# Differential attention with the values as the stationary operand, for two query tiles at a time

**Profiler page.** How to read it: one execution, slowest core, us unless ns; L and a number is a source line. 1 busy time by engine, 2 the same in 40 slices (tenths; PEclk the granted TensorE clock), 3 DMA queues, 4 the chain that set the end, 5 groups by cost and what they waited for, 6 DMA issues and landing times.

```text
span 929.4 us, 16620 instructions
## 1 busy us (share of the span) xinstructions
PE 906.1 (97%) x6648; PEld 832.4 (90%) x6648; DVE 473.8 (51%) x1099; ACT 362.4 (39%) x878; POOL 117.0 (13%) x210
## 2 busy tenths in 40 slices
PE   5999999999999999999999999999999999999996
PEld 4799999989999999999899989988998999998884
DVE  5623477741217776244564455446538775751223
ACT  6655444431335454134443344334435332420110
POOL 2001133310002332000000000000000002530000
PEclk9999999999999999999999999999999999999999
DMA  8021013122110213151132201221114235731222
GB/s 279 15 60 46 24 52 88 48 75 73 46 46 24 78 31 94 53 196 31 40 140 75 76 1 47 75 76 47 47 47 156 77 94 162 232 134 45 91 91 79
DMA packets 85903, 74.11 MB, mean 80 GB/s; under 512 B 4730, under 2 KB 78148, under 8 KB 85572
## 3 DMA queue, kind: packets, MB, share of 16 engines
q1 hardware_dynamic: 85828, 73.06, 25.8%
HBM read 53.32 MB, written 19.73 MB: 79 GB/s over the span
## 4 chain that ended last, share of the span: by engine, by line
PE 94%; DVE 2%; issue 1%; ACT 1%; DMA 1%; POOL 0%; SPq 0%; DVEq 0%; POOLq 0%; ACTq 0%
PE proj_bank L1423 20%; PE proj_bank L1425 19%; PE proj_bank L1424 19%; PE score_banks L1423 5%; PE score_banks L1425 5%; PE score_banks L1424 5%; PE turn_bank L1683 4%; PE score_banks L1650 4%; PE turn_bank L1667 2%; PE turn_bank L1539 1%; PE turn_bank L1598 1%; PE score_banks L1583 1%; PE turn_bank L1601 1%; DVE branch_out L1285 1%; PE score_banks L1449 1%
## 5 line engine op out<-in xcount | busy, mean ns | idle before, releaser
L1423 PE MATMUL proj_bank<-x_hi,w_hi 128*128 128x352 f32 x1032 | 342.7, 332 | 0.0
L1425 PE MATMUL proj_bank<-x_hi,w_lo 128*128 128x352 f32 x1032 | 332.2, 322 | 0.0
L1424 PE MATMUL proj_bank<-x_lo,w_hi 128*128 128x352 f32 x1032 | 331.3, 321 | 0.0
L1423 PEld LDWEIGHTS proj_bank<-x_hi,w_hi 128*128 128x128 f32 x1032 | 194.1, 188 | 2.2 <-issue 0.4
L1424 PEld LDWEIGHTS proj_bank<-x_lo,w_hi 128*128 128x128 f32 x1032 | 194.7, 189 | 0.0
L1425 PEld LDWEIGHTS proj_bank<-x_hi,w_lo 128*128 128x128 f32 x1032 | 193.7, 188 | 0.0
L629 DVE TENSOR_TENSOR w_lo<-w_raw,w_hi 128x1024 fp32r<-128x1024 f32 x49 | 59.9, 1222 | 65.0 <-ACT w_hi L625 65.0
L997 ACT ACTIVATE probs<-score_banks,softmax_stats 128x128 f32<-128x128 f32 (+8 forms) x72 | 51.2, 712 | 77.3 <-DVE softmax_stats L1339 61.7
L1050 POOL TENSOR_TENSOR decays<-log_decay 128x128 f32<-128x128 f32 (+1 forms) x122 | 47.5, 423 | 151.3 <-ACT log_decay L934 151.3
L1065 POOL TENSOR_TENSOR stats<-stats,minus_half 128x1 f32<-128x1 f32 (+1 forms) x36 | 19.7, 547 | 367.4 <-DVE stats L1372 367.4
L1336 DVE TENSOR_REDUCE softmax_stats<-score_banks 128x1 f32<-128x128 f32 (+8 forms) x72 | 51.6, 717 | 18.5 <-PE score_banks L1654 18.3
(11 more groups left out here) (193 smaller groups left out, 1419.4 us busy)
## 6 DMA issues: line engine op xcount, KB each, us to landing
w_raw<-in_w_in SPq DMA_DIRECT2D x44, 512.0 KB, 4.6
merge_tanh_scratch<-feature_stage SPq DMA_DIRECT2D x16, 528.0 KB, 3.1
feature_stage<-merge_tanh_scratch SPq DMA_DIRECT2D x10, 528.0 KB, 3.8
x_rows<-in_x_prompt SPq DMA_DIRECT2D x8, 512.0 KB, 6.0
w_raw<-in_w_out SPq DMA_DIRECT2D x8, 512.0 KB, 4.3
branch_out<-in_x_prompt SPq DMA_DIRECT2D x8, 512.0 KB, 3.6
out<-branch_out SPq DMA_DIRECT2D x8, 512.0 KB, 2.6
tokens_stage<-merge_tanh_scratch SPq DMA_DIRECT2D x6, 528.0 KB, 3.7
```

The lines of the kernel that those rows point to most:

```text
L1423: nc.tensor.matmul(out, wh, xh, start=first, stop=False)
L1424: nc.tensor.matmul(out, wh, xl, start=False, stop=False)
L1425: return nc.tensor.matmul(out, wl, xh, start=False, stop=last)
```

**Starting point.**

- median of 3 runs: 931.6 us (931.3 to 932.33)
- the profiled execution's own time: 931.17 us
- span of its profile: 929.4 us
- busy TensorE matmul / weight load: 906.1 us (97%) / 832.4 us (90%)
- busy VectorE / ScalarE / GpSimd: 473.8 / 362.4 / 117.0 us
- granted TensorE clock, mean: 0.998 of full speed
- share of the chain that ended last, on TensorE: 94%
- of it `aV` (L1683) / scores (L1650) / `aX` (L1667): 4% / 4% / 2%

**Reference program.**

```python
def diff_attend(q, k, v, lam, mask):
    s = jnp.einsum('bqhmd,bkhmd->bhmqk', q, k).astype(jnp.float32) * (DA_DK ** -0.5)
    if mask is not None:
        s = jnp.where(mask, s, -jnp.inf)
    p = jax.nn.softmax(s, axis=-1)
    a = p[:, :, 0] - lam * p[:, :, 1]
    return jnp.einsum('bhqk,bkhv->bqhv', a.astype(v.dtype), v)
...
    # merge_branches
    oa = rmsnorm(oa.astype(x.dtype), da_norm_g) * (1.0 - lam_init)
    oa = oa.reshape(bsz, t, DA_WIDTH) * jax.nn.silu(da_gate)
    ob = rmsnorm(ob.astype(x.dtype), gla_norm_g).reshape(bsz, t, GLA_VW) * jax.nn.silu(gla_gate)
    g_a, g_b = jnp.split(jax.nn.sigmoid(merge_logits), 2, axis=-1)
    mixed = g_a * (oa @ w_branch_a) + g_b * (ob @ w_branch_b)
    return x + mixed @ w_out
```

**Change tried.** The product `aV` is done once for two neighbouring query tiles (a pair; the sample tile stays alone and keeps its form). The values are now the stationary operand, and the turned probabilities of both tiles are the moving one, 256 columns wide; the key tile that only the second tile of the pair sees has 128 columns. The result has the value features on the partitions. ScalarE copies it out of PSUM (`OT`), and a new stage `aB` turns it back with two transposes, one for each tile. The scaling, the norm and the output transposes are done for a pair at a time (`NPAIR` is 5 for a head). There is now one buffer of turned probabilities (`AT`) with the width of two tiles, where there were two of one tile. In steps without an `aV` the stage `aX` stands behind the first unit. The waits on these stages elsewhere now count pairs.

```diff
+NPAIR = TT // 2 + 1
...
+def tile_pair(g):
+
+    return list(range(2 * g, min(2 * g + 2, NTT)))
+
+
+def ends_pair(i):
+
+    return i % 2 == 1 or i == TT
...
         now, one, two, three = (at_step(s - n) for n in range(4))
         if now:
             stages.append(("aS",) + now)
-        if three:
-            stages.append(("aN",) + three)
-        if two:
-            stages.append(("aV",) + two)
+        values = (two[0], two[1] // 2) if two and ends_pair(two[1]) else None
+        normed = (three[0], three[1] // 2) if three and ends_pair(three[1]) else None
+        turned = values if values and values[1] < NPAIR - 1 else None
+        if normed:
+            stages.append(("aN",) + normed)
+        if values:
+            stages.append(("aV",) + values)
+        later_turn = []
         if one:
-            stages.append(("aX",) + one + (0,))
-        middle = []
+            (stages if values else later_turn).append(("aX",) + one + (0,))
+        middle = later_turn[:1] if one and not values else []
         if one and len(groups(len(key_tiles(one[1])))) == 2:
             middle.append(("aX",) + one + (1,))
         if now:
             middle.append(("aC",) + now)
+        if turned:
+            middle.append(("aB",) + turned)
         for n, u in enumerate(units):
             unit(*u)
             stages.extend(middle)
@@ -255,13 +272,14 @@
                     stages.append(("cload", now[0] + 1))
         stages.extend(more)
         stages.extend(middle)
-        if three:
-            stages.append(("aO",) + three)
-        if two:
-            stages.append(("aQ",) + two)
+        if normed:
+            stages.append(("aO",) + normed)
+        if values:
+            stages.append(("aQ",) + values)
 
     def load(s):
-        return sum(w * len(key_tiles((s - n) % NTT)) for n, w in ((0, 2), (1, 1), (2, 2)))
+        i = (s - 2) % NTT
+        return sum(w * len(key_tiles((s - n) % NTT)) for n, w in ((0, 2), (1, 1))) + 2 * len(key_tiles(i)) * ends_pair(i)
 
...
-                AT=[al(f"probsT{s}", [P, TT, P]) for s in range(2)],
-                OS=al("da_out", [P, DV]), OC=al("da_out_scaled", [P, DV]), ONA=al("da_out_normed", [P, DV]))
-            al("recurrent_rest", [P, REST - H * T])
+                AT=al("probsT", [P, TT, 2 * P]), OT=al("da_out_turned", [P, 2, P]),
+                OS=al("da_out", [P, 2, DV]), OC=al("da_out_scaled", [P, 2, DV]), ONA=al("da_out_normed", [P, 2, DV]))
+            al("recurrent_rest", [P, REST - H * T - 3 * DV - 2 * P])
...
                     h, i, q = st[1], st[2], st[3]
                     s = NTT * h + i
                     n = ntok(i)
-                    if s >= 2:
-                        h2, i2 = divmod(s - 2, NTT)
-                        filled(act, ("aV", h2, i2))
+                    if NPAIR * h + i // 2:
+                        filled(act, ("aV",) + divmod(NPAIR * h + i // 2 - 1, NPAIR))
+                    half = P * (i % 2)
                     gr = groups(len(key_tiles(i)))[q]
                     filled(act, st)
                     for r, lo, hi in evac_parts(i, gr):
-                        last = nc.scalar.activation(t_["AT"][s % 2][0:r, lo:hi, 0:n],
+                        last = nc.scalar.activation(t_["AT"][0:r, lo:hi, half:half + n],
                                                     psum3(turn, 4, P)[0:r, lo - gr[0]:hi - gr[0], 0:n], ACT.Copy)
                     last.then_inc(free, 1)
+                elif kind == "aV" and st[2] < NPAIR - 1:
+                    h, p = st[1], st[2]
+                    if h or p:
+                        filled(act, ("aB", h, p - 1) if p else ("aB", h - 1, NPAIR - 2))
+                    filled(act, st)
+                    nc.scalar.activation(t_["OT"][:, :, :].rearrange("p m t -> p (m t)"), turn[:, 0:2 * P],
+                                         ACT.Copy).then_inc(free, 1)
                 elif kind == "aQ":
-                    h, i = st[1], st[2]
-                    n = ntok(i)
-                    act.wait_ge(s_oc, NTT * h + i + 1)
-                    nc.scalar.activation(t_["OC"][0:n, :], t_["OC"][0:n, :], ACT.Square,
-                                         accum_out=stat[0:n, 58:59]).then_inc(s_oss, 1)
+                    h, p = st[1], st[2]
+                    n = ntok(2 * p)
+                    act.wait_ge(s_oc, NPAIR * h + p + 1)
+                    for m, i in enumerate(tile_pair(p)):
+                        last = nc.scalar.activation(t_["OC"][0:n, m, :], t_["OC"][0:n, m, :], ACT.Square,
+                                                    accum_out=stat[0:n, 48 + m:49 + m])
+                    last.then_inc(s_oss, 1)
...
                 elif kind == "aN":
-                    h, i = st[1], st[2]
-                    s, n = NTT * h + i, ntok(i)
-                    dve.wait_ge(s_ors, s + 1)
-                    if s:
-                        h1, i1 = divmod(s - 1, NTT)
-                        filled(dve, ("aO", h1, i1))
-                    nc.vector.tensor_scalar(t_["ONA"][0:n, :], t_["OS"][0:n, :], stat[0:n, 61:62],
-                                            stat[0:n, 60:61], ALU.mult, ALU.mult).then_inc(s_ona, 1)
+                    h, p = st[1], st[2]
+                    v, n = NPAIR * h + p, ntok(2 * p)
+                    dve.wait_ge(s_ors, v + 1)
+                    if v:
+                        filled(dve, ("aO",) + divmod(v - 1, NPAIR))
+                    for m, i in enumerate(tile_pair(p)):
+                        last = nc.vector.tensor_scalar(t_["ONA"][0:n, m, :], t_["OS"][0:n, m, :], stat[0:n, 54 + m:55 + m],
+                                                       stat[0:n, 52 + m:53 + m], ALU.mult, ALU.mult)
+                    last.then_inc(s_ona, 1)
...
-                elif kind == "aV":
-                    h, i = st[1], st[2]
-                    s, n = NTT * h + i, ntok(i)
+                elif kind == "aB" or (kind == "aV" and st[2] == NPAIR - 1):
+                    h, p = st[1], st[2]
+                    v, n, k = NPAIR * h + p, ntok(2 * p), len(tile_pair(p))
                     filled(dve, st)
-                    if s:
-                        dve.wait_ge(s_ona, s)
-                        dve.wait_ge(s_oss, s)
-                    nc.vector.tensor_scalar(t_["OS"][0:n, :], turn[0:n, 0:DV], sm[0:n, s % 4, 6:7], None,
-                                            ALU.mult).then_inc(free, 1)
+                    if v:
+                        dve.wait_ge(s_ona, v)
+                        dve.wait_ge(s_oss, v)
+                    for m, i in enumerate(tile_pair(p)):
+                        last = nc.vector.tensor_scalar(t_["OS"][0:n, m, :], turn[0:n, DV * m:DV * (m + 1)],
+                                                       sm[0:n, (NTT * h + i) % 4, 6:7], None, ALU.mult)
+                    last.then_inc(free, 1)
                     freed(dve, st)
-                    link(nc.vector.tensor_scalar(t_["OC"][0:n, :], t_["OS"][0:n, :], OSC, OCLAMP, ALU.mult, ALU.min))
-                    nc.vector.tensor_scalar(t_["OC"][0:n, :], t_["OC"][0:n, :], -OCLAMP, None,
+                    link(nc.vector.tensor_scalar(t_["OC"][0:n, 0:k, :], t_["OS"][0:n, 0:k, :], OSC, OCLAMP, ALU.mult, ALU.min))
+                    nc.vector.tensor_scalar(t_["OC"][0:n, 0:k, :], t_["OC"][0:n, 0:k, :], -OCLAMP, None,
                                             ALU.max).then_inc(s_oc, 1)
...
                 elif kind == "aO":
-                    h, i = st[1], st[2]
-                    n = ntok(i)
+                    h, p = st[1], st[2]
+                    n = sum(ntok(i) for i in tile_pair(p))
+                    cols = slice(2 * P * p, 2 * P * p + n)
                     filled(dve, st)
-                    if h == 0 and i == 0:
+                    if h == 0 and p == 0:
                         dve.wait_ge(s_obst, 16)
-                    nc.vector.scalar_tensor_tensor(out=OAB[:, h, tok(i)], in0=turn[:, 0:n], scalar=norm_g[:, 2:3],
-                                                   in1=t_["GATE"][h % 2][:, tok(i)],
+                    nc.vector.scalar_tensor_tensor(out=OAB[:, h, cols], in0=turn[:, 0:n], scalar=norm_g[:, 2:3],
+                                                   in1=t_["GATE"][h % 2][:, cols],
                                                    op0=ALU.mult, op1=ALU.mult).then_inc(free, 1)
...
                 elif kind == "aV":
-                    h, i = st[1], st[2]
-                    s, n = NTT * h + i, ntok(i)
-                    kt = key_tiles(i)
-
-                    for q in range(len(groups(len(kt)))):
-                        freed(pe, ("aX", h, i, q))
-                    if i == 0:
+                    h, p = st[1], st[2]
+                    i = tile_pair(p)[-1]
+                    n, kt = ntok(i), key_tiles(i)
+
+                    for i1 in tile_pair(p):
+                        for q in range(len(groups(len(key_tiles(i1))))):
+                            freed(pe, ("aX", h, i1, q))
```

(55 more changed lines are left out.)

**After the run.** The kernel needs nearly the same time, 0.44% more.

The changed kernel takes 935.79 us (median of 4 runs, 935.61 to 936.12) against 931.61 us for the kernel before (931.3 to 932.33): a ratio of 1.0044, 95% interval 1.0032 to 1.0055. The profiled execution took 935.61 us, its span is 933.8 us.

A forecast was written before the change was run, and what follows sets the result against it. TensorE, busy 29.92 of 30 us in the attention steps, was taken as the bound. Transposes +3.5, product starts -1.5 and output transposes -1.0 gave +1.0 us (-0.6 to +2.5); forecast no measurable change, 932.5 us, range 929.3 to 936.0.

The forecast's parts named there:

- slower at 0.30: Whole kernel: the chance given to a time slower by over 0.2%; within 0.2% had 0.48, faster 0.22.
- The way to slower that it named: Combined result passing ScalarE, one buffer of turned probabilities: 0.3 us of waiting in each of 16 pairs brings 937 us.
- the turning back: TensorE, after the product: two added transposes for each of 16 pairs at 0.11 us, +3.5 us.
- The swap itself saves next to nothing: Products on TensorE: columns set the cost, 32.3 us before and after; the weight loads removed were already hidden.
- starts that were to vanish (-1.5 us and -1.0 us): TensorE, 16 stages fewer each: half of 0.19 us per product start, -1.5; 0.06 us per output transposes' stage, -1.0.
- VectorE has fewer, longer operations, off the path: VectorE in the attention steps: its changed operations lie off the path; no term in the sum.

**Why the prediction was right or wrong.**

The prediction summed TensorE's work to +1.0 us (between -0.6 and +2.5), forecast no measurable change at 932.5 us and put slower at 0.30. The kernel became 4.2 us slower. That is outside the bounds of the sum and inside the range of 929.3 to 936.0 by 0.2 us only. The way to slower that it named, a wait in every pair of query tiles, did not come in that form, and two savings it counted on did not come at all, so that the time still lies in the range is partly luck.

**The main cause is the turning back.** With its two transposes a pair left out, and the copy and the order kept, the kernel took 931.5 us instead of 935.8: they cost 4.3 us on an engine that was busy 30.00 of 30 us. The prediction had +3.5 us (32 at 0.11 us), the right mechanism and nearly the right size.

**The swap itself saves next to nothing: right.** Columns set the price. An instruction with 256 columns takes 0.216 us, one with 128 takes 0.112; predicted were 0.224 and 0.112. In the traces the wide form is worth about 1 us in all (0.9 in the chain, 1.1 in TensorE's work), where the prediction had none. Of 288 weight loads 160 are left, and no more than this went with them, so the loads had been hidden.

**The step that failed first: starts that were to vanish (-1.5 us and -1.0 us).** The prediction took half of 0.19 us in each of 16 fewer product stages, and 0.06 us in each of 16 fewer stages of output transposes. These are not costs of those stages. Behind the scores, whose matmuls use 64 rows, the next start comes 0.202 us after the last score matmul's, whether a product follows (18 times in the changed kernel) or a projection unit, the matmuls that fill TensorE between the stages (14 times), and the first instruction then takes 0.1 us more. Take the product out of a step, and the unit behind the scores pays. The last matmuls of the scores and what follows, in the kernel before with a product:

```profile
455.69 0.34 PE L1654 MATMUL score_banks<-chunk_mask 64*128 64x64 f32 x4
455.95 0.71 PE L1683 MATMUL turn_bank<-da_v,probsT 128*128 128x128 f32 x4
```

and in the changed kernel with a unit, whose second matmul starts 0.27 us after the first instead of 0.16:

```profile
452.48 0.34 PE L1685 MATMUL score_banks<-chunk_mask 64*128 64x64 f32 x4
452.75 0.43 PE L1454 MATMUL proj_bank<-x_hi,w_hi 128*128 128x352 f32 x1
453.02 0.32 PE L1455 MATMUL proj_bank<-x_lo,w_hi 128*128 128x352 f32 x1
```

The Trainium skill, TensorEngine Tiling (Array Packing), Key Properties, says that a change of tiling mode drains TensorE. The trace agrees in so far as the start behind the 64-row matmuls is late by the same 0.202 us whatever comes; the draining itself it does not show. The output transposes are alike. From the last matmul of a unit to the next scores it takes 0.362 us with one of them (26 times before), 0.472 us with two and 0.247 us with none. So a pair saves 2 x 0.362 - 0.472 - 0.247 = 0.005 us, not 0.06. With pairs and the new order, but the old operands, TensorE's own work (its time in the attention stretch less its waits) fell by only 0.4 us against the kernel before, not by 2.5.

**The step that failed second: "VectorE has fewer, longer operations, off the path".** Fewer they are, but one is in a worse place. The prediction named new waits as the way to slower, through ScalarE's copy and the single buffer of turned probabilities, at 0.3 us in each of 16 pairs. Waits came (4.2 us against 1.4 us with the old operands in pairs), but not there: the kernel with old operands has the single buffer too, an idle copy on ScalarE left it at 929.6 us, and the copy moved to VectorE left the changed kernel at 935.3 us. What brings most of them is that VectorE scales the product only behind the combination of the two softmaxes: with that place, and ScalarE's copy that it needs, the kernel with old operands went from 930.4 to 932.3 us, with waits up from 1.4 to 3.7 us. The waits of the changed kernel sit in five places, not in all 16 pairs.

So the difference, step by step, in times of kernels that each add one part: pairs and order with the old operands -1.3 us (931.7 to 930.4); VectorE's later place with ScalarE's copy +1.9 (932.3); the swapped, wide product -0.8 (931.5); the turning back +4.3 (935.8). The third is smaller than the intervals of those two times, and rests on the trace. The two waits between transposes of the probabilities (0.9 and 0.7 us in the changed kernel; 0.5 and 0.8 us with the later place alone, 0.5 us without it) were not taken away by themselves.

**What to carry to other kernels.**

Where columns set the price of a matmul, swapping the operands changes little by itself (1 us of 935 here); what the swap forces behind it, here a turning back on the same full engine, is its price. Pairing alone gained 1.3 us here, so try such a bundle's parts one by one. Before the cost of a start is booked as saved, look at whether it belongs to the stage that goes or to the one ahead of it, which stays; and when an operation moves on an engine that is half idle, look at which idle time it filled and what it now stands ahead of.

**What the runs showed of the hardware.**

A long wait cost twice here. In the changed kernel with the transposes of the probabilities moved ahead of the first unit in every step (941.1 us), TensorE sat idle for 2.75 us, and the unit's matmuls behind it then started 0.29 us apart instead of 0.16. The granted clock (third figure from the end of a window's row) was 1.00 in the stretch of the wait, at the level of 2.4 GHz, and 0.57 in the one behind it, most of it at the level of 1.2 GHz:

```profile
560.00:566.00 6.00, 3.80 (x26) 3.01 (x24) 2.40 (x4) 1.91 (x5) 0.00 (x0) 1.00 0.63 174
566.00:570.00 4.00, 3.45 (x14) 3.45 (x15) 3.07 (x12) 1.25 (x7) 0.69 (x1) 0.57 0.02 7
```

The same kernel shows it again behind the wait ahead of the recurrent branch (0.58 between 720 and 724 us). In the two stretches 18 intervals between starts of unit matmuls are 0.13 to 0.28 us longer than usual, 2.7 us in all, on top of the waits. Behind the waits of the changed kernel, at most 1.5 us of idle time, the clock stayed at full speed (1.00 between 714 and 718 us, around the longest).
